# Eight output chunks multiplied inside the second value round

**Trace summary.** The page is one execution under the profiler, slowest core; times in us unless marked ns, Lnnn a source line. Parts: engine busy times, 40 slices in busy tenths (PEclk is TensorE's granted clock), DMA queues, the critical chain, the costliest instruction groups (busy, mean ns, idle before and its releaser), DMA issues.

```text
span 1262.3 us, 15293 instructions; the slowest of 8 cores (1238.6 to 1262.3 us)
## 1 busy us (share of the span) xinstructions
PE 1126.9 (89%) x5424; PEld 869.9 (69%) x5424; DVE 985.4 (78%) x1344; ACT 685.9 (54%) x906; POOL 73.6 (6%) x66
## 2 busy tenths in 40 slices
PE   4777898999999999999999999987789898978785
PEld 1222586989888888888887888855556666655554
DVE  4787657786868897887569876478899999999877
ACT  3766544343434444352465553355678787867664
POOL 0323300000000000000005100000000000011000
PEclk8888899888889999999999999989799998998887
DMA  9999765877677878774235677889999999999992
GB/s 284 317 325 339 233 209 164 253 223 219 221 220 232 271 229 272 244 265 134 84 110 192 198 225 267 292 280 331 333 326 338 331 326 343 331 326 335 337 327 114
DMA packets 87196, 328.34 MB, mean 260 GB/s; under 512 B 9936, under 2 KB 10576, under 8 KB 83024
## 3 DMA queue, kind: packets, MB, share of 16 engines
q1 hardware_dynamic: 84528, 320.53, 78.3%
q10 hardware_dynamic: 2592, 6.82, 1.6%
HBM read 326.78 MB, written 0.52 MB: 259 GB/s over the span
## 4 chain that ended last, share of the span: by engine, by line
PE 42%; DVE 27%; DMA 14%; issue 8%; ACT 5%; DVEq 2%; POOL 1%; ACTq 0%; POOLq 0%
PE acc L829 19%; DVE w L1480 18%; PE sc L973 9%; DMA raw<-wstream 5%; ACT w L1142 4%; DMA rawb<-wstream 3%; DMA xst<-xc 3%; PE acc L1034 3%; PE acc L991 2%; DVE adab L1810 2%; PE qb L849 2%; DMA raw_ybuf<-wstream 2%; PE tb L814 1%; DVEq L2071 1%; DMA raw<-wown 1%
## 5 line engine op out<-in xcount | busy, mean ns | idle before, releaser
L829 PE MATMUL acc<-x,w 128*128 128x512 f32 (+1 forms) x1920 | 384.9, 361 | 1.6 <-DVE w L1480 1.6
L829 PEld LDWEIGHTS acc<-x,w 128*128 128x128 f32 x1920 | 322.3, 199 | 49.2 <-issue 1.9
L1480 DVE TENSOR_TENSOR w<-rawb,w 128x1024 fp32r<-128x1024 f32 x216 | 256.3, 1245 | 27.2 <-ACT w L1142 26.6
L1480 DVE TENSOR_TENSOR w<-raw,w 128x1024 fp32r<-128x1024 f32 (+1 forms) x140 | 169.2, 1218 | 104.9 <-ACT w L1142 104.3
L1142 ACT ACTIVATE w<-raw 128x1024 fp32r<-128x1024 f32 (+1 forms) x140 | 146.2, 1049 | 185.3 <-PE acc L829 75.8
L1142 ACT ACTIVATE w<-rawb 128x1024 fp32r<-128x1024 f32 x216 | 216.0, 1049 | 31.2 <-DMA rawb<-wstream 15.0
L1034 PE MATMUL acc<-w,fhl 128*128 128x512 f32 x512 | 145.1, 430 | 27.0 <-DVE w L1480 26.4
L1100 PE MATMUL sc<-w,uhl 128*128 128x512 f32 x512 | 148.9, 440 | 15.9 <-DVE w L1480 7.0
L1810 DVE CUSTOM_DVE_ANT_0 adab<-adab,silrow 128x1024 f32<-128x1024 f32 x128 | 156.1, 1221 | 0.1
L1100 PEld LDWEIGHTS sc<-w,uhl 128*128 128x128 f32 x512 | 103.3, 213 | 60.8 <-issue 24.4
L1034 PEld LDWEIGHTS acc<-w,fhl 128*128 128x128 f32 x512 | 98.8, 204 | 64.9 <-ACT w L1142 32.0
(11 more groups left out here) (265 smaller groups left out, 1214.0 us busy)
## 6 DMA issues: line engine op xcount, KB each, us to landing
rawb<-wstream SPq DMA_DIRECT2D x222, 512.0 KB, 18.4
adab<-wada_late SPq DMA_DIRECT2D x128, 512.0 KB, 5.0
raw<-wstream SPq DMA_DIRECT2D x95, 512.0 KB, 5.1
adar<-wada_early SPq DMA_DIRECT2D x32, 1024.0 KB, 9.8
raw<-wown SPq DMA_DIRECT2D x41, 512.0 KB, 5.3
raw_ybuf<-wstream SPq DMA_DIRECT2D x16, 512.0 KB, 18.7
raw_mix<-wstream SPq DMA_DIRECT2D x14, 512.0 KB, 18.8
xst<-xc ACTq DMA_DIRECT2D x16, 384.0 KB, 9.1
```

The costliest lines, as they stand in the source:

```text
L829: ins = pe.matmul(bank[:, lo:hi], w2[slot_of(n)][:, w, kk * P:(kk + 1) * P], token_tiles(CK * j + kk, x)[:, lo // P:hi // P, :, :], start= ...
L1480: tt(wlo(slot)[:, 0:w], raw_of(n)[0][:, 0:w], w2[slot].bitcast(f32)[:, 0, 0:w], ALU.subtract).then_inc(S["lo_ready"], 1)
```

**Starting point.**

| | us |
|---|---|
| time, median of 3 runs | 1251.57 (1251.46 to 1252.45) |
| the profiled execution, its time | 1264.06 |
| its span on the slowest core, 4 | 1262.3 |
| spans of the other cores | 1238.6 to 1260.5 |

**Computes.**

```python
qd, kd, vd, qh, zf, zb, ih, gh = split_projection(modulate(h, sh1, sc1) @ w_in[l])
...
o_da = da_output(diff_attend(qd, keys, vals, lam), da_norm_w[l], lam_init, h.dtype)
...
o_hg = hg_output(o_f + flip(o_b), gh, hg_norm_w[l], h.dtype)
...
def finish_layer(h, mixed, gt1, sh2, sc2, gt2, w_out, ln1_g, ln1_b, w_ff1, w_ff2, ln2_g, ln2_b):
    y = mixed @ w_out
    h = layer_norm(ALPHA * h + gt1 * y, ln1_g, ln1_b)
    u = modulate(h, sh2, sc2)
    ff = jnp.square(jax.nn.relu(u @ w_ff1)) @ w_ff2
    return layer_norm(ALPHA * h + gt2 * ff, ln2_g, ln2_b)
```

**Modification.** Output chunks 0 to 7 (the attention half into the first 1024 output columns) are multiplied in steps 24 to 31, one a step, behind `valued(m - 1)`. They go into `tq`, the two banks that held the turned parts (`tb`, `qb`), since `acc` holds the values; what the second half of the values needed of `tb` and `qb` goes to the halves of `sc`. Each of the eight is split a step ahead, into two slots that the value round leaves unused. Their rooms are loaded again from step 26 on with six feed-forward chunks. Output chunks 10, 13, 18 and 22 are multiplied whole, where 3, 6, 9, 12, 18 and 22 were. The rest of the output stage begins with chunk 8, and the work on the second half's norms moves to between chunks 8 and 14. Chunks are numbered anew in the order of their use.

```diff
@@ -96,11 +96,14 @@
 
 OUT_SLOTS = (2, 4, 0, 1, 3)
 OUT_AHEAD = 2
-WHOLE = (3, 6, 9, 12, 18, 22)
+WHOLE = (10, 13, 18, 22)
 V0 = A_CHUNKS
 VALUES = 2 * KT
 OUT0 = V0 + VALUES
 OUT_CHUNKS = 2 * KT
+WITH_VALUES = HEADS
+OUT_STEP = VALUES - WITH_VALUES
+OUT_LATE = OUT0 + WITH_VALUES
 FF0 = OUT0 + OUT_CHUNKS
 BLOCKS = DFF // 512
 SKIP_BLOCK = 11
...
@@ -165,6 +168,19 @@
     return NUMBER["stripe", h, c]
 
 
+def value_chunk(m):
+
+    return V0 + m + max(0, m - OUT_STEP + 1)
+
+
+def out_chunk(c):
+
+    return V0 + OUT_STEP + 2 * c if c < WITH_VALUES else OUT0 + c
+
+
+VALUE_AT = {value_chunk(m): m for m in range(VALUES)}
+
+
 def ff1_chunk(b, i):
...
@@ -180,8 +196,9 @@
 ONE_SHOT_OUT = 3
 ONE_SHOT_FF = 3
 ROW_ENDS = 9
-WHOLE_CHUNKS = {OUT0 + c for c in WHOLE}
-SPLIT_LATE = [n for n in range(OUT0, N_CHUNKS) if n not in WHOLE_CHUNKS]
+WHOLE_CHUNKS = {out_chunk(c) for c in WHOLE}
+SPLIT_LATE = [n for n in range(OUT_LATE, N_CHUNKS) if n not in WHOLE_CHUNKS]
+REFILLED = WITH_VALUES - OUT_AHEAD
 
 
 def split_before(n):
...
@@ -193,9 +210,9 @@
 
     room, last = {}, {}
     for i in range(OUT_AHEAD):
-        room[OUT0 + i] = f"ybuf{i}"
+        room[out_chunk(i)] = f"ybuf{i}"
     for i in range(AHEAD_BASES):
-        room[OUT0 + OUT_AHEAD + i] = i
+        room[out_chunk(OUT_AHEAD + i)] = i
     for i in range(ONE_SHOT_OUT):
         room[FF0 - ONE_SHOT_OUT + i] = f"map{i}"
     for i in range(ONE_SHOT_FF):
...
@@ -204,7 +221,7 @@
         room[FF0 + ONE_SHOT_FF + i] = AHEAD_BASES + i
     assert len(room) == FF0 - OUT0 + ONE_SHOT_FF + RAW_A
     free = [(n + RING_B * (n in WHOLE_CHUNKS), n, r) for n, r in room.items() if r in range(BASES)]
-    free += [(OUT0 + 14, None, "gate"), (FF0 - 0.5, None, "mix0"), (FF0 - 0.4, None, "mix1")]
+    free += [(OUT0 + 18, None, "gate"), (FF0 - 0.5, None, "mix0"), (FF0 - 0.4, None, "mix1")]
     free += [(FF0 - 0.3, None, "ybuf0"), (FF0 - 0.2, None, "ybuf1"), (FF0 - 0.1, None, "xo")]
     for n in range(FF0 + ONE_SHOT_FF + RAW_A, N_CHUNKS):
         choice = min((f for f in free if n < N_CHUNKS - ROW_ENDS or f[2] not in ("ybuf0", "ybuf1")), key=lambda f: f[0])
...
@@ -428,8 +446,10 @@
     acc_all = ps("acc", 2048)
     acc = [acc_all[:, 0:1024], acc_all[:, 1024:2048]]
     sc = ps("sc", 1024)
-    tb = ps("tb", 512)
-    qb = ps("qb", 512)
+    tq = ps("tq", 1024)
+    tb, qb = tq[:, 0:512], tq[:, 512:1024]
+    turned_values = [tb, sc[:, 0:512]]
+    squared_means = [qb, sc[:, 512:1024]]
 
     S = {n: nc.alloc_semaphore(n) for n in (
         "hi_ready", "lo_ready", "chunk_used", "main_free0", "main_free1", "ada_loaded0", "ada_loaded1", "ada_loaded2",
...
             return ring_at(n) % RING_A
-        return (n - V0) % 2 if n < OUT0 else OUT_SLOTS[(split_before(n) - OUT0) % RING_B]
+        if n in VALUE_AT:
+            return VALUE_AT[n] % 2
+        return OUT_SLOTS[(n - V0) // 2 % 2] if n < OUT_LATE else OUT_SLOTS[(split_before(n) - OUT_LATE) % RING_B]
 
     def free_at(n):
 
         if n < V0:
             return n - RING_A + 1
-        if n < OUT0:
-            return max(p for p in range(n) if slot_of(p) == slot_of(n)) + 1
-        if n < OUT0 + OUT_AHEAD:
+        if n in (out_chunk(0), out_chunk(1)):
             return V0 + KT
+        if n < OUT_LATE or SPLIT_LATE.index(n) < RING_B - 1:
+            return max(p for p in range(n) if p not in WHOLE_CHUNKS and slot_of(p) == slot_of(n)) + 1
         at = SPLIT_LATE.index(n)
-        if at < RING_B:
-            return OUT0 - 1 if slot_of(n) == 0 else OUT0
-        return SPLIT_LATE[at - RING_B] + 1
+        return OUT_LATE if at < RING_B else SPLIT_LATE[at - RING_B] + 1
 
     def splits(n):
 
         if n < V0:
             return range(STARTED if n == STARTED else min(n + RING_A - 1, V0), min(n + RING_A, V0))
-        if n == OUT0:
+        if n == OUT_LATE:
             return SPLIT_LATE[OUT_AHEAD:RING_B]
         if n == FF0:
...
@@ -669,8 +691,8 @@
 
             def values_load(i):
 
-                sp.wait_ge(S["lo_ready"], V0 + i - RAW_A + 1)
-                load(V0 + i)
+                sp.wait_ge(S["lo_ready"], value_chunk(i - RAW_A) + 1)
+                load(value_chunk(i))
 
             values_load(0)
             values_load(1)
...
@@ -683,7 +705,7 @@
 
                     sp.wait_ge(S["o_full"], 1)
                     for i in range(OUT_AHEAD):
-                        load(OUT0 + i)
+                        load(out_chunk(i))
                 for i in range(IN_VALUES):
                     if m < KT or rawb_step(i) != m - KT:
                         continue
...
@@ -694,16 +716,20 @@
                         sp.wait_ge(S["ada_summed"], ADA_TURNS)
                     else:
                         sp.wait_ge(S["y_full"], m + 1)
-                    load(OUT0 + OUT_AHEAD + i)
+                    load(out_chunk(OUT_AHEAD + i))
+                if m >= OUT_STEP + OUT_AHEAD:
+                    n = FF0 + ONE_SHOT_FF + RAW_A + m - OUT_STEP - OUT_AHEAD
+                    sp.wait_ge(S["lo_ready"], FORMER[n] + 1)
+                    load(n)
                 if m == VALUES - 1:
                     sp.dma_start(xo[:, :, :], xown).then_inc(S["xo_loaded"], 16)
             sp.wait_ge(S["y_full"], VALUES)
             for n in range(OUT0 + OUT_AHEAD + AHEAD_BASES, FF0 + ONE_SHOT_FF):
                 load(n)
             for i in range(RAW_A):
-                sp.wait_ge(S["lo_ready"], OUT0 - RAW_A + i + 1)
+                sp.wait_ge(S["lo_ready"], value_chunk(VALUES - RAW_A + i) + 1)
                 load(FF0 + ONE_SHOT_FF + i)
-            for n in range(FF0 + ONE_SHOT_FF + RAW_A, N_CHUNKS):
+            for n in range(FF0 + ONE_SHOT_FF + RAW_A + REFILLED, N_CHUNKS):
                 former = FORMER[n]
                 if former is None and ROOM[n] == "gate":
                     sp.wait_ge(S["scaled"], 2)
...
@@ -995,11 +1021,10 @@
             def values_turned(n):
 
                 pe.wait_ge(S["acc_taken"], 2 * n + 2)
-                pe.wait_ge(S["t_free"], 2 * HEADS)
-                if n == 1:
-                    pe.wait_ge(S["o_ready"], 1)
+                if n == 0:
+                    pe.wait_ge(S["t_free"], 2 * HEADS)
                 for h in range(HEADS):
-                    ins = pe.matmul(tb[:, OWN * h:OWN * (h + 1)], ybuf[:, HV * h:HV * (h + 1)], stack[:, :], start=True, stop=True)
+                    ins = pe.matmul(turned_values[n][:, OWN * h:OWN * (h + 1)], ybuf[:, HV * h:HV * (h + 1)], stack[:, :], start=True, stop=True)
                 ins.then_inc(S["o_full"], 1)
 
             def mean_squares(n):
...
@@ -1023,62 +1082,29 @@
                     mean_squares(0)
                 if m > 0:
                     valued(m - 1)
+                if m == OUT_STEP:
+                    pe.wait_ge(S["mix_ready"], 1)
+                if m >= OUT_STEP:
+                    k = m - OUT_STEP
+                    rows_of(out_chunk(k), mix[:, k, :, :], tq, k == 0, False)
             valued(VALUES - 1)
 
-            def rows_of(n, act, half, first, last):
-
-                chunk_ready(n)
-                for b in range(2):
-                    for w in range(2):
-                        col = half * 1024 + b * 512
-                        ins = pe.matmul(acc_all[:, col:col + 512], act, w2[slot_of(n)][:, w, b * 512:(b + 1) * 512],
...
@@ -1116,7 +1142,7 @@
                     k, half = i % 4, i // 4
                     if b == BLOCKS - 1 and i == FF2_CHUNKS - 2:
                         turned(1, 0)
-                    rows_of(ff2_chunk(b, i), fhl[b % 2][:, k, :, :], half, b == 0 and k == 0, b == BLOCKS - 1 and k == 3)
+                    rows_of(ff2_chunk(b, i), fhl[b % 2][:, k, :, :], acc_all[:, 1024 * half:1024 * (half + 1)], b == 0 and k == 0, b == BLOCKS - 1 and k == 3)
                     if i == 1 and b + 1 < BLOCKS:
                         hidden_turned(b + 1)
 
...
@@ -1353,13 +1379,13 @@
 
                 act.wait_ge(S["y_full"], m + 1)
                 if m > 1:
-                    act.wait_ge(S["chunk_used"], V0 + m - 1)
+                    act.wait_ge(S["chunk_used"], value_chunk(m - 2) + 1)
                 act.activation(y2[m % 2][:, :, 0, :], blocks_of(sc[:, m % 2 * BANK:(m % 2 + 1) * BANK]), ACT.Copy).then_inc(S["y_hi"], 1)
 
             for m in range(VALUES):
                 if m > 0:
                     unit_take(FIRST_UNITS + UNITS * m)
-                split_hi(V0 + m)
+                split_hi(value_chunk(m))
                 if m == 0:
                     unit_take(FIRST_UNITS)
                 unit_take(FIRST_UNITS + UNITS * m + 1)
...
@@ -1369,9 +1395,11 @@
                     values_taken(0)
                 gathered_high(m)
                 unit_take(FIRST_UNITS + UNITS * m + 2)
+                if OUT_STEP <= m + 1 < VALUES:
+                    split_hi(out_chunk(m + 1 - OUT_STEP))
                 if m == VALUES - 1:
-                    for n in range(OUT_AHEAD):
-                        split_hi(OUT0 + n)
```

(100 more changed lines are left out.)

**Predicted.** The prediction took TensorE to bound the kernel where the change acts and the load stream to set the end; 6.7 us for later rooms less 7.9 us of early loads gave -1.2 us, so 1250.3 us, range 1247.3 to 1253.0 us.

**Effect.** The kernel needs nearly the same time, 0.4% more.

| | before | after |
|---|---|---|
| time, median of 6 runs, us | 1252.01 (1251.46 to 1324.84) | 1256.97 (1254.95 to 1259.39) |
| ratio | | 1.004 (1.0027 to 1.0054) |
| profiled span, median of 8 cores, us | 1244.5 | 1250.2 |

A forecast was written before the change was run, and what follows sets the result against it.

The forecast's parts named there:

- TensorE's work moves, it does not shrink: Eight output chunks, 7.6 us, leave the output stage and lengthen the value round, so the move itself gives TensorE nothing.
- 6.7 forecast: End of the value round: the last gathered product, releasing the last rooms, comes seven output chunks later, 6.7 us.
- the way to a slower kernel that the prediction named: Value round: waits for two weight slots add 0.7 us in seven steps, 4.9 us, giving 1255.2 us; chance of slower 0.12.
- The feed-forward half starts some 2 us earlier: Output stage: two chunks that were split now take 1.8 us less, so the feed-forward half could start earlier.
- The chunks in store hide it: At output chunk 16, a stall of 2 or 3 us for rows would be hidden by chunks already loaded.
- The end is the time when the stream becomes continuous plus what is still to load: five early chunks, 7.9 us: Load stream: five feed-forward chunks loaded in the value round leave 7.9 us less to load afterwards.
- the sum of 6.7 and 7.9 us: At the kernel's end: 6.7 us for later rooms less 7.9 us for early loads, -1.2 us.

**Why the prediction was wrong.**

It forecast 1250.3 us, 1.2 us less than before, in a range up to 1253.0 us. Measured were 1256.97 us, a ratio of 1.004 (1.0027 to 1.0054). The main cause is a wait of TensorE that the change uncovers in the output stage: before output chunk 16 it stands 4.3 us for the scaled rows of the second half of `mix` and then runs at half clock. So the feed-forward half starts 2.9 us later than before, not 2 us earlier, and the load stream, whose store of chunks is full at that moment, goes on later with it. With the norm work of that half placed one to two chunks sooner, and nothing else, that start came 4.3 us earlier than in the changed kernel and the mean span of the cores fell by 4.5 us, from 1255.8 to 1251.3 us (the kernel before had 1253.4 on the same chip).

Starts are counted below from the turning of the attention half's values early in the second value round, a place that is the same in both kernels. The standstill is the time in which the DMA engines were unused between 850 and 900 us.

Point by point:

- **TensorE's work moves, it does not shrink** (eight output chunks at 0.95 us). Right: a step of the value round grew by 0.94 us, and the last gathered product, which frees the last rooms, ended 6.5 us later, against 6.7 forecast. The slots and waits of the value round cost nothing more; the way to a slower kernel that the prediction named did not happen.
- **The feed-forward half starts some 2 us earlier.** Wrong by 5 us: it started at 139.2 us, before at 136.3. The output stage was taken as a sum of TensorE's rows. Before the change, sixteen output chunks hid the chain of the second half (turning, squares, mean squares, root, reciprocal, scaling, high and low rows); eight of them now run before that chain can begin. It reaches from the mean squares at 824.2 us to the rows at 835.3 us, 11.1 us, of which the reciprocal alone takes 3.35. Of that TensorE is busy 1.1 us with the mean squares and 5.7 us with the five chunks between them and chunk 16, four split and one whole; 4.3 us are left. Without the wait the forecast nearly holds: where it was taken away, by multiplying chunks 16 to 31 with the rows of the first half, the start came at 134.3 us, against 135.7 for the kernel before on another chip.
- **The chunks in store hide it.** This is the step that decided the sign. The store was taken from its far end: at 1131 us it is empty, so the stream sets the pace there. But at the start of the feed-forward half it is full, in the kernel before too: SyncE issues no load for 13.8 us there. Feed-forward chunk 38 has no room until chunk 3 is split, 3.3 us behind the first feed-forward product. Where the transfers under way end sooner than that, whatever delays that product delays the other 218 loads, and these set the end. In the kernel before, with only the norm work (and the one room that it frees) placed so late that TensorE waits 4.5 us, the first product came 7.2 us later and the cores took 7.8 us more; nothing was hidden.
- **The end is the time when the stream becomes continuous plus what is still to load: five early chunks, 7.9 us.** Right where the room allows it, and only there. Without the wait at chunk 16 the early loads were worth 7.3 us (a mean span of 1258.8 us with them put late, else 1251.5). That kernel, with the early loads and no wait, was 2.4 ± 0.7 us under the kernel before, where the sum of 6.7 and 7.9 us forecast 1.2 us less. With the wait the early loads were worth some 2 us, most of the rest being lost in a standstill of 4.8 us. The end follows the later of two times: when chunk 37 has landed, and when chunk 3 is split. In the kernel before the two nearly coincide (standstill 0.9 us, in the changed kernel 4.7); the change moved the first one forward and the second one back. With the early loads put late, taking the wait away made the feed-forward half start 5.1 us earlier and take 5.1 us longer: there the stream was the later of the two.
- **The balance.** In the traces of the result the later start gives 2.9 of the 5 us. The other 2 us are in the stretch behind it (376.4 against 374.4 us), where the stream ran at 330.9 GB/s in place of 332.9. On another chip both kernels streamed alike, 328.1 and 328.2 GB/s, with the start 3.5 us later and the mean span 2.4 ± 0.9 us longer. So those 2 us are not shown to belong to the change. The time itself did not rise on that chip, at a ratio of 0.9995 (0.9955 to 1.0034), which does not exclude 3 us. The two traces of the result are of single executions, and in that of the kernel before two cores ran 17 us behind the rest; what slowed the stream there is open.

**What to carry to other kernels.**

Where a stream of loads fills a store of fixed size, find the first load that has to wait for a room and what frees it: the end follows the later of "the stream has come this far" and "the consumer has got this far", and a gain on one of them is worth only the distance to the other. When work is moved out of a stage, list what it was hiding there: a dependent chain of 11 us needs as much independent work between its start and its first reader. A store that runs empty late in the kernel does not tell whether it was full early on.

**What the runs showed of the hardware.**

- A wait of TensorE cost over half as much again behind it: 4.3 us of standing, then work at the granted clock of 0.50, worth 2.4 us more. With the norm work one to two chunks sooner the wait at the same place was 1.7 us, and the granted clock stayed at 1.00.
- A reciprocal of 128x512 float32 took VectorE 3.35 us, a multiplication of two tiles of that size 0.69 us.
- The rate of the load stream, at a DMA share of 1.0, was 332.9 and 330.9 GB/s in the two traces of the result, where the kernel before took 1252 us, and 327.6 to 328.2 in the seven on the two chips where it took 1261 to 1262 us, whichever kernel ran. The kernel before took 374.4 us from the first feed-forward product to the end at the higher rate and 379.0 at the lower, 4.6 us more, as much as the effect that was looked for. So only kernels run on one chip can be held against each other. The Trainium skill, "HBM Reference", Specifications (TRN2), gives about 358 GB/s per core; the rate here from 900 to 1200 us was at most 332.9, median of the cores.
